# Normalised input transposed by DMA instead of by TensorE in a hybrid decoder layer

### What does this kernel compute?

```python
h = rms_norm(x, norm_w)
proj = h @ w_in          # q, k, v, gates of both mixers, merge gates
o_a = sliding_window_attention(rope(q), rope(k), v, sinks) * silu(a_gate)
y_a = o_a @ w_a_proj
o_b = gated_linear_attention(b_q, b_k, b_v, log_a)
y_b = (rms_norm(o_b) * silu(b_gate)) @ w_b_proj
merged = sigmoid(m_a) * y_a + sigmoid(m_b) * y_b
out = rms_norm(x + merged @ w_out, final_norm_w)
```

### What does the change do?

Each block is transposed from HB straight into the ring by one DMA issued by SyncE, with a semaphore for each of the two blocks of a group (`dT0`, `dT1`). TensorE's transposes and ScalarE's copies of them are gone, and with them the turn that they took in the PSUM tile `tp`. Q waits for both transposes of its group; the squares of block j wait for the transpose of block j-2, which read the same buffer.

```diff
 # tensor_program
-            def hT(j):
-                e.wait_ge(s["v_h"], j + 1)
-                claim_tp("a_hT", j + 1)
-                for k in range(8):
-                    m = e.transpose(out=tp8[:, k, :], in_=HB[j % 2][:, k * 128:(k + 1) * 128], identity=ident[:])
-                m.then_inc(s["p_hT"], 1)
 ...
-                if q == 0:
-                    e.wait_ge(s["a_hT"], 2)
+                if u == 0:
+                    e.wait_ge(s["dT0"], 16 * (g + 1))
+                    e.wait_ge(s["dT1"], 16 * (g + 1))
 # vector_program, h(j)
-                if j >= 2:
-                    e.wait_ge(s["p_hT"], j - 1)
 # scalar_program, sq(j)
+                if j >= 2:
+                    e.wait_ge(s["dT%d" % (j % 2)], 16 * (j // 2))
 ...
-            def hT(j):
-                e.wait_ge(s["p_hT"], j + 1)
-                g, b = j // 2, j % 2
-                if g >= RING and b == 0:
-                    e.wait_ge(s["dhs%d" % (g % RING)], 16)
-                e.activation(out=hr(g)[:, :, tok(b)], in_=tp8, func=AF.Copy).then_inc(s["a_hT"], 1)
 # sync_program
+            def hT(j):
+                g, b = j // 2, j % 2
+                e.wait_ge(s["v_h"], j + 1)
+                if g >= RING and b == 0:
+                    e.wait_ge(s["dhs%d" % (g % RING)], 16)
+                    e.wait_ge(s["p_MA"], 2 * (g - RING) + 2)
+                e.dma_start_transpose(out=hr(g)[:, :, tok(b)], in_=HB[b]).then_inc(s["dT%d" % b], 16)
+
             def h_store(g):
-                e.wait_ge(s["a_hT"], 2 * g + 2)
+                e.wait_ge(s["dT0"], 16 * (g + 1))
+                e.wait_ge(s["dT1"], 16 * (g + 1))
 ...
             x_load(2)
+            hT(0)
             x_load(3)
             e.dma_start(out=gup_sb[:], in_=gup).then_inc(s["dgup"], 16)
+            hT(1)
             x_load(4)
+            hT(2)
             swap_q(0)
 ...
             for g in range(NG):
                 last = g == NG - 1
+                if 2 * g + 3 < NBLK:
+                    hT(2 * g + 3)
                 if 2 * g + 6 < NBLK:
                     x_load(2 * g + 6)
 ...
                 if not last:
                     swap_q(2 * g + 2)
+                    if 2 * g + 4 < NBLK:
+                        hT(2 * g + 4)
                     if 2 * g + 7 < NBLK:
                         x_load(2 * g + 7)
                     swap_k(g + 1)
```

More of the change, by code:

```diff
@@ L29 @@
 SEM_NAMES = (
-    "dx0 dx1 dx2 dconst dpos0 dpos1 dnw dgup dlate dlow dkv dtab dcs0 dcs1 dsw dswk dhs0 dhs1 dhs2 dhs3 dh0 dh1 dh2 dh3 "
+    "dx0 dx1 dx2 dconst dpos0 dpos1 dnw dgup dlate dlow dkv dtab dcs0 dcs1 dsw dswk dT0 dT1 dhs0 dhs1 dhs2 dhs3 dh0 dh1 dh2 dh3 "
     "dys0 dys1 dyl0 dyl1 dxb0 dxb1 dst0 dst1 "
-    "p_hT p_Q p_KV p_GA p_MA p_YA p_sc p_pv p_oT p_LOW p_GK p_QE p_KE p_V p_GB p_MB p_YB p_OUT "
+    "p_Q p_KV p_GA p_MA p_YA p_sc p_pv p_oT p_LOW p_GK p_QE p_KE p_V p_GB p_MB p_YB p_OUT "
     "p_att p_kT p_o p_inc p_ob "
@@ L38 @@
     "v_low v_scan v_qe v_ke v_atm v_vo v_ob v_sgb v_inc v_obT v_yb v_mrg v_cadd v_vc v_fin "
-    "a_tab a_sinkexp a_sq a_hT a_exp a_tga a_tma a_gk a_ln a_dec a_eb a_enb a_V a_kT a_sqo a_tgb a_tmb a_csq "
+    "a_tab a_sinkexp a_sq a_exp a_tga a_tma a_gk a_ln a_dec a_eb a_enb a_V a_kT a_sqo a_tgb a_tmb a_csq "
     "g_set g_sel g_rs g_T g_K g_rso g_S g_mrg g_rc"
@@ L493, in tensor_program @@
             e.wait_ge(s["g_set"], 2)
-            hT(0)
-            hT(1)
             Q(0)
             KV(0)
-            hT(2)
             Q(1)
@@ L514, in tensor_program @@
                     elif sl == 1:
-                        if 2 * g + 3 < NBLK:
-                            hT(2 * g + 3)
                         if g > 0:
@@ L534, in tensor_program @@
                     elif sl == 5:
-                        if 2 * g + 4 < NBLK:
-                            hT(2 * g + 4)
                         if g > 0:
@@ L1047, in gk @@
                     e.wait_ge(s["v_h"], NBLK)
+                    e.wait_ge(s["dT0"], 16 * NG)
+                    e.wait_ge(s["dT1"], 16 * NG)
                 if i % 2 == 0 and i > 0:
```

### What did one profiled run look like?

How to read it: one execution, slowest core, us unless ns; L and a number is a source line. 1 busy time by engine, 2 the same in 40 slices (tenths; PEclk the granted TensorE clock), 3 DMA queues, 4 the chain that set the end, 5 groups by cost and what they waited for, 6 DMA issues and landing times.

```text
span 773.5 us, 16397 instructions; the slowest of 8 cores (763.6 to 773.5 us)
## 1 busy us (share of the span) xinstructions
PE 701.1 (91%) x6336; PEld 550.9 (71%) x6336; DVE 421.6 (55%) x666; ACT 275.3 (36%) x419; POOL 187.4 (24%) x152
## 2 busy tenths in 40 slices
PE   1643789999999999999999999999999999999993
PEld 0522678788888888876987758777687676886961
DVE  6522646767676767655453455454554436554454
ACT  3230344444444434235232542225523244233221
POOL 4040111112112111120151331503315034151421
PEclk9975999999999999999999999999999999999997
DMA  8999642324832223199984013121130120301214
GB/s 215 191 228 170 144 118 76 111 77 104 203 110 76 84 76 97 50 181 178 170 171 94 15 41 123 42 89 35 42 124 15 40 84 15 114 25 44 81 42 136
DMA packets 33102, 77.94 MB, mean 101 GB/s; under 512 B 4593, under 2 KB 7153, under 8 KB 33026
## 3 DMA queue, kind: packets, MB, share of 16 engines
q1 hardware_dynamic: 22050, 55.37, 23.8%
q0 software_dynamic: 10976, 21.53, 17.7%
HBM read 71.41 MB, written 17.56 MB: 115 GB/s over the span
## 4 chain that ended last, share of the span: by engine, by line
PE 81%; DMA 7%; DVE 4%; issue 3%; ACT 2%; SPq 1%; POOL 1%; DVEq 0%; POOLq 0%; ACTq 0%
PE bigB L262 28%; PE bigA L262 26%; PE bigA L272 7%; PE bigB L272 6%; DMA tabs<-ys 2%; DMA ws<-w_units 2%; PE ps L313 2%; PE pk L325 2%; DVE r L618 1%; PE tp L336 1%; DMA r<-r 1%; DMA ro<-ro 1%; PE bigA L378 1%; PE ps L467 1%; PE tp L490 1%
## 5 line engine op out<-in xcount | busy, mean ns | idle before, releaser
L262 PE MATMUL bigA<-hR,ws 128*128 128x256 bf16 x1504 | 178.5, 279 | 10.1 <-DMA ws<-w_units 10.1
L262 PE MATMUL bigB<-hR,ws 128*128 128x256 bf16 x1568 | 182.0, 275 | 0.0
L262 PEld LDWEIGHTS bigA<-hR,ws 128*128 128x128 bf16 x1504 | 148.6, 100 | 33.1 <-issue 12.5
L262 PEld LDWEIGHTS bigB<-hR,ws 128*128 128x128 bf16 x1568 | 152.7, 99 | 22.3 <-issue 3.4
L1027 ACT ACTIVATE ra<-ps 128x1024 bf16<-128x1024 f32 x60 | 61.3, 1021 | 99.9 <-PE ps L313 99.9
L1246 POOL TENSOR_TENSOR ra<-r 128x1024 bf16<-128x1024 f32 x16 | 38.0, 2374 | 159.5 <-DMA r<-r 159.5
L262 PE MATMUL bigB<-GR,ws 128*128 128x256 bf16 x544 | 62.1, 272 | 1.4 <-DVE GR L799 1.0
L262 PEld LDWEIGHTS bigB<-GR,ws 128*128 128x128 bf16 x544 | 52.7, 98 | 9.5 <-issue 3.5
L698 DVE TENSOR_TENSOR ra<-ra,maskF 128x1024 bf16<-128x1024 bf16 x60 | 48.9, 815 | 14.2 <-ACT ra L1027 13.9
L262 PE MATMUL bigA<-GR,ws 128*128 128x256 bf16 x480 | 54.9, 273 | 1.3 <-DVE GR L810 0.8
L262 PEld LDWEIGHTS bigA<-GR,ws 128*128 128x128 bf16 x480 | 46.4, 98 | 8.2 <-issue 3.0
(11 more groups left out here) (165 smaller groups left out, 999.9 us busy)
## 6 DMA issues: line engine op xcount, KB each, us to landing
ws<-w_units POOLq DMA_DIRECT2D x18, 1024.0 KB, 17.1
x<-x SPq DMA_DIRECT2D x27, 512.0 KB, 4.1
r<-r SPq DMA_DIRECT2D x64, 128.0 KB, 2.3
out<-x SPq DMA_DIRECT2D x15, 512.0 KB, 4.7
hscr<-hR SPq DMA_DIRECT2D x8, 512.0 KB, 3.5
yscr<-ys SPq DMA_DIRECT2D x16, 256.0 KB, 2.2
hR<-hscr SPq DMA_DIRECT2D x8, 512.0 KB, 4.1
ys<-yscr SPq DMA_DIRECT2D x16, 256.0 KB, 2.6
```

The costliest lines, as they stand in the source:

```text
L262: m = e.matmul(p[:, c * 256:(c + 1) * 256], lhsT=w[:, k, c * 128:(c + 1) * 128], rhs=src[:, k, :], start=(k == 0), stop=(k == 7))
```

### What were the times without the change?

| Figure | Before |
|---|---|
| profiled execution, slowest core | 775.05 us, span 773.5 us |
| TensorE matmul busy | 701.1 us (91%) |
| VectorE / ScalarE / GpSimd busy | 421.6 / 275.3 / 187.4 us |
| DMA, mean | 101 GB/s, 77.94 MB |
| DMA in the first three fortieths of the span (58 us) | 215, 191, 228 GB/s; engines busy 0.8, 0.9, 0.9 |
| chain that ended last | PE 81%, DMA 7%, DVE 4% |

### What happened to the run time?

Slower: a run takes 4.6% more time than it did.

The kernel takes 809.38 us, the median of four runs (807.99 to 810.35), against 774.0 us before: a ratio of 1.0462, 95% interval 1.0432 to 1.0492. The change made it slower by 4.6%, some 35 us. Some executions are slower, with the cores of one die at a lower granted clock; the times and medians here leave them out.

What follows compares the result with a forecast made beforehand. It took TensorE as the bound from about 97 to 400 us, and weight loads filling the DMA engines before that. Terms of -8 (gain), +7 (start) and +4 (steady stage) summed to +3 us: 777 us, range 765 to 810.

Steps and rivals of the forecast that it cites:

- the dearest case: Steady stage: if a block's transpose takes 12 us, seven groups lose 3 us each and the time is near 795 us.
- The start, priced at 7 us: Before about 97 us: three transposes delay VectorE's wait, 3.6 us at copy rate, about 7 us at half that rate.
- the table stores: In the start VectorE waits 17.5 us for these stores, which land in 15.6 us behind the weights; three transposes precede them.
- the first Q: In the start, at 23.1 us: later too if its two blocks' transposes land after its weights; no size given.
- The steady stage, priced at 4 us: About 97 to 400 us: transposes with an even chance of missing their window, counted as 4 us over seven groups.
- a window of 9.1 us: Steady stage: time for issue and transpose, from a block normalised at 185.9 us to its group's first matmul at 195.0.
- The forecast's estimate of 10.5 us per block: Transposing DMA of one block, from the Trainium skill's 1309 ns per 128x128: just over the time available.
- The gain, put at 8 us: TensorE without its transposes: thirteen groups behind the start give 6 to 8 us, plus some VectorE waits gone.
- the price of 0.45 to 0.61 us for each block: Steady stage on TensorE: a group of eight transposes takes 0.61 us, the next matmul starts 0.45 us after it.

### Why was the prediction right in direction and too small in size?

I forecast 777 us with a range of 765 to 810; 809.4 us lies at its very end, and that it lies within is in part luck: the dearest case that I had worked out gave 795 us.

**The main cause.** A transposing DMA of one block goes in 1,024 pieces of 256 bytes, and where weight loads are queued on the same DMA engines it lands in 15 to 33 us instead of 3.0 to 3.5. With the transpose replaced by a plain copy of the same bytes in the same pieces the kernel took 807.2 us, in 512-byte pieces 794.8, in 2 KB pieces 775.9, all with the same 82.13 MB. So it is the number of packets, not the bytes, and the transposing itself accounts for 2 us at most. Under the load each piece that an engine must pass costs 0.15 to 0.22 us, and one weight packet occupies an engine for 0.20 us: each piece waits its turn behind one weight packet. The packet counts show the turns: while the first block was under way, from 16 to 31 us, the weight queue passed 1,169 packets and SyncE's queue 1,109. The Trainium skill, page "DMA: Bandwidth & Descriptors", section "Queues, rings and completion order", states that each DMA engine goes round robin between its queues a packet at a time; these counts agree with it, if each 256-byte piece is a packet, as the profile counts them.

**The start, priced at 7 us, cost 26.** This is the term that failed. I took three transposes as 0.75 MB at 215 GB/s and doubled that for slow transposing. That is a price in bytes, and it was put on the wrong wait, the table stores, where VectorE's wait even fell from 17.5 to 13.4 us. I had named the first Q, the projection that reads the first two blocks, but gave it no number. It moved from 23.1 to 48.9 us, since the first two blocks landed only at 31.3 and 48.8 us, one behind the other, 17.5 us for the second. With the first four blocks through TensorE again the first key matmul was back at 28.1 us (29.0 before), and the kernel was 1.0% slower than before, not 4.6%.

**The steady stage, priced at 4 us, cost 10 in one step.** (A step is the time from one group's first key matmul to the next group's.) I took the DMA engines as free in this stage, put an even chance on a block missing a window of 9.1 us and counted 4 us over seven groups. In quiet steps transposes land in 3.0 to 3.5 us, and none misses it. The one that does is the one beside the two loads of the value weights, 17.3 us: TensorE waits 9.1 us, and the next 32 matmuls take 5.33 us in place of 3.66, 1.7 us more; less 1.0 us for the work gone that is about the 9.9 us by which the step grew. With those loads issued after the transpose the kernel took 800.2 us in place of 809.4, and the step 37.0 us. The forecast's estimate of 10.5 us per block did not hold: a quiet block takes a third of it, a loaded one more than that.

**The gain, put at 8 us, is there in part.** Quiet steps went from 37.9 to 36.9 or 37.0 us, 1 us for two blocks, as the price of 0.45 to 0.61 us for each block had it. But only the quiet steps show it, 4 to 5 us in all. It is hidden by the loads: with the first four blocks on TensorE and the value weights later, the quiet steps keep it, and the step with the loads, which now run beside a transpose and the half swaps, gives about 5 us back on the slowest core. That kernel took 773.9 us, no different from before (ratio 0.9987, 0.9963 to 1.0011); only the mean span of its eight cores is shorter, 765.3 us against 767.9.

### What carries over to other kernels?

Price a DMA by its packets as well as its bytes: count the pieces per engine, and where another queue keeps the engines full, charge each piece one packet of that queue (here 0.20 us), and what stands ahead of it in its own queue as well. A transposing DMA with its 256-byte pieces belongs where the engines are quiet, and not in front of the first matmul while weights stream in. When work moves from a compute engine to DMA, look up in the timeline which bulk loads run in each stretch, before averaging over stages.

### What did the runs show that I had not expected?

The second transposing DMA held SyncE's queue for 18.80 us, the third for 10.09 and the fourth for 11.83, while those that landed in 3.0 to 3.5 us held it for 1.24 to 1.98. With plain copies in as many pieces the second copy held it for 3.61 us and the input load behind it for 16.09. With 512-byte pieces nothing of this showed in the start, and much of the loss remained, so no cost of the hold itself is shown; but whatever stands behind such an instruction in the queue is issued late.

In the start of after the DMA engines moved almost nothing for about 3 us (some 36 to 39 us), with the second transpose and weight loads still to land. All eight cores show such a gap of 2.5 to 3.5 us, and with plain copies in as many pieces none does. Its cause is open; it may be the 2.4 us by which the first Q came earlier with the copies.

In the wait for the transpose beside the value weights TensorE's granted clock fell, and TensorE went on at the lower one. Stretches of after: start and end, length, busy us of TensorE, its weight loads, VectorE, ScalarE and GpSimd, the granted clock as a share of 2.4 GHz, DMA share and GB/s:

```profile
220.00:229.00 9.00, 0.10 (x1) 0.13 (x2) 1.15 (x3) 1.33 (x2) 0.00 (x0) 0.62 1.07 174
229.00:235.00 6.00, 6.00 (x49) 4.49 (x49) 0.53 (x1) 0.04 (x1) 0.00 (x0) 0.72 0.66 210
235.00:240.00 5.00, 5.00 (x55) 4.54 (x53) 4.72 (x9) 2.00 (x2) 0.00 (x0) 1.00 0.46 107
```

TensorE was busy for 0.10 us of the first 9; the share of 0.62 there and 0.72 in the next 6 us is a mix of the 1.2 and 2.4 GHz levels, and from 235 us it is full again. It made the wait of 9.1 us one of 10.8. With the first four blocks on TensorE and the value weights later, a wait of 3.43 us was followed by the same: the next 32 matmuls took 2.5 us more.
